# Two-layer trunk with experts: gathers that leave empty slots out, and w_down read in 8 KB runs

**Profiler page.** One profiled execution on the slowest core, in us unless ns is written; L12 is line 12 of the kernel. 1 busy time (PEld: TensorE's weight loads), 2 busy tenths in 40 slices (PEclk: granted clock), 3 DMA queues, 4 the chain that ended last, 5 costly groups with the idle time before them and its releaser, 6 DMA issues.

```text
span 1587.7 us, 22513 instructions
## 1 busy us (share of the span) xinstructions
PE 1449.7 (91%) x8621; PEld 808.5 (51%) x8683; DVE 625.4 (39%) x1257; ACT 325.2 (20%) x681; POOL 189.8 (12%) x257
## 2 busy tenths in 40 slices
PE   6999999599999989999899899996999998999996
PEld 5644654455545544554445676453554554544453
DVE  3488422433333333333324465123334323332333
ACT  1230420012111111111211365100212111211120
POOL 2424200100000000000003400001000000000000
PEclk9999999799999999999999999997999999999999
DMA  8210351689999999999900230537799999999995
GB/s 317 89 40 0 111 210 43 257 332 376 416 417 418 415 417 416 417 415 417 405 29 1 98 119 1 218 121 290 289 415 417 416 415 417 417 416 415 417 418 205
DMA packets 98535, 455.07 MB, mean 287 GB/s; under 512 B 18320, under 2 KB 19376, under 8 KB 65712
## 3 DMA queue, kind: packets, MB, share of 16 engines
q1 hardware_dynamic: 93360, 437.54, 68.5%
q0 software_dynamic: 5120, 16.78, 2.8%
HBM read 448.01 MB, written 6.29 MB: 286 GB/s over the span
## 4 chain that ended last, share of the span: by engine, by line
PE 86%; DVE 5%; issue 4%; POOL 2%; DMA 1%; ACT 1%; SPq 0%; DVEq 0%; POOLq 0%; ACTq 0%
PE ps L1365 29%; PE ps L1423 15%; PE ps L1112 12%; PE ps L1387 9%; PE ps L1189 5%; PE ps L1125 4%; PE ps L1342 2%; PE ps L1148 2%; PE ps L1135 2%; DVE x_res L997 2%; PE ps L1375 1%; PE ps L1102 1%; PE ps L1307 1%; POOL head_ss L445 1%; POOL ring L459 1%
## 5 line engine op out<-in xcount | busy, mean ns | idle before, releaser
L1365 PE MATMUL ps<-ring,buf 128*64 128x256 f32 x3904 | 451.1, 384 | 1.7 <-DVE buf L971 1.7
L1365 PEld LDWEIGHTS ps<-ring,buf 128*64 128x64 f32 x3904 | 283.0, 138 | 155.5 <-issue 37.4
L1423 PE MATMUL ps<-ring,buf 128*64 128x512 f32 x1024 | 236.6, 616 | 42.8 <-issue 42.6
L1112 PE MATMUL ps<-w_mix,buf 128*128 128x512 f32 (+3 forms) x704 | 248.3, 513 | 0.0
L1387 PE MATMUL ps<-buf 128*128 128x512 bf16 x706 | 176.0, 382 | 19.5 <-issue 9.5
L1112 PEld LDWEIGHTS ps<-w_mix,buf 128*128 128x128 f32 x704 | 133.7, 192 | 109.0 <-issue 91.2
L997 DVE TENSOR_TENSOR x_res<-x_res,ps 128x512 f32<-128x512 f32 x256 | 170.8, 687 | 39.5 <-PE ps L1387 38.4
L1423 PEld LDWEIGHTS ps<-ring,buf 128*64 128x64 f32 x1024 | 83.5, 141 | 173.8 <-issue 172.8
L981 DVE TENSOR_TENSOR buf<-buf,ps 128x256 f32<-128x256 f32 x64 | 26.9, 421 | 316.3 <-PE ps L1365 316.3
L1387 PEld LDWEIGHTS ps<-buf 128*128 128x128 bf16 x768 | 60.4, 98 | 123.5 <-DVE x_res L997 48.6
L1011 DVE SCALAR_TENSOR_TENSOR buf<-ps,gate_now,buf 128x512 f32<-128x512 f32 x64 | 48.0, 751 | 184.8 <-ACT buf L704 184.8
(11 more groups left out here) (153 smaller groups left out, 1079.0 us busy)
## 6 DMA issues: line engine op xcount, KB each, us to landing
ring<-in_w_down_dram SPq DMA_DIRECT2D x64, 2048.0 KB, 19.2
ring<-in_w_up_dram SPq DMA_DIRECT2D x62, 2048.0 KB, 24.2
ring<-in_w_gate_dram SPq DMA_DIRECT2D x60, 2048.0 KB, 23.9
w_mix<-in_w_out_dram SPq DMA_DIRECT2D x2, 4096.0 KB, 13.1
w_mix<-in_w_gate_dram SPq DMA_DIRECT2D x4, 2048.0 KB, 13.1
ring<-in_w_in_dram SPq DMA_DIRECT2D x1, 6144.0 KB, 25.5
w_mix<-in_w_in_dram SPq DMA_DIRECT2D x3, 2048.0 KB, 25.0
xn_dram<-buf SPq DMA_DIRECT2D x8, 512.0 KB, 2.6
```

Of the source, the lines that this page charges most:

```text
L1112: last = T.matmul(out, src[:, c, cols], w[:, c, lo:hi], start=c == 0, stop=c == CHUNKS - 1)
L1365: last = T.matmul(ps[CAP * hf:CAP * hf + CAP, 1 + part, 0:256], x_c, w[:, c, 256 * hf:256 * hf + 256], start=c == 0, stop=c == CHUNKS - 1)
L1423: last = T.matmul(ps[CAP * u:CAP * u + CAP, 4 + hf, :], h_c, w[u][:, c, 512 * hf:512 * hf + 512], start=c == 0, stop=c == 3)
```

**Starting point.**

- median of 3 runs: 1589.18 us (1588.46 to 1590.95)
- profiled execution: 1589.52 us, span 1587.7 us
- PE busy: 1449.7 us (91%)
- DVE, ACT, POOL busy: 625.4, 325.2, 189.8 us
- moved by DMA: 455.07 MB, mean 287 GB/s
- DMA packets: 98,535, of which under 2 KB 19,376, under 8 KB 65,712

**Reference program.**

```
D_MODEL, SEQ, N_EXPERTS, TOP_K_INNER, D_EXPERT = 1024, 512, 32, 2, 512

def hierarchical_moe(x, ...):            # x normalised
    p_group = softmax(xt @ w_rg + b_rg); pg_top, g_sel = top_k(p_group, 1)
    le_sel = (xt @ w_re[g_sel] + b_re)   # 8 experts of that group
    pe_top, e_sel = top_k(softmax(le_sel), 2)
    gates = pg_top * pe_top / sum(pe_top)
    expert_ids = g_sel * 8 + e_sel
    # for each token and each of its two experts e:
    h = silu(x @ w_gate[e]) * (x @ w_up[e])
    y += gate * (h @ w_down[e])
```

**Patch.** It does two things. A slot that no token fills gets a row number beyond the table: the tile's part of a row number is now lowered by 8192, and 8192 is added back to every slot, so that an empty one keeps 8192. The gather gets a bounds check that leaves such rows out. And w_down is read so that a partition takes two neighbouring rows of w_down in each half (8 KB together) instead of four rows 128 apart (4 KB each); h is transposed from every second column, so that its rows stand in the same order. The number of matmuls, transposes and DMA instructions stays the same.

```diff
+NOWHERE = 8192.0
...
-    put("iota_token", 2 * np.arange(PARTS)[None] + 2)
-    put("row", 2 * p[:, None] + 2)
-    put("tile_row", 2 * PARTS * np.arange(TILES)[None])
-    put("half", (p >= CAP)[:, None])
-    put("half_back", (p >= CAP)[:, None] - 2.0)
+    put("iota_token", 2 * np.arange(PARTS)[None])
+    put("row", 2 * p[:, None])
+    put("tile_row", 2 * PARTS * np.arange(TILES)[None] - NOWHERE)
+    put("slot_row", (p >= CAP)[:, None] + NOWHERE)
...
-            return halves + [a[f"w_down_{l}"][e].rearrange("(c p) n -> p c n", p=PARTS)]
+            return halves + [a[f"w_down_{l}"][e].rearrange("(h p j) n -> p h (j n)", h=2, p=PARTS)]
 
         def in_runs(part, j):
 
-            return part if j % 3 == 2 else part.rearrange("p (h j) n -> p h (j n)", h=2)
+            return part.rearrange("p (h j) n -> p h (j n)", h=2)
...
                     pool.indirect_dma_start(out=xg[u], out_offset=None, in_=xn_dram.rearrange("t (h d) -> (t h) d", h=2),
-                                            in_offset=bass.IndirectOffsetOnAxis(ap=fetch_now[:, u:u + 1], axis=0)).then_inc(s.xg_in[u], 16)
+                                            in_offset=bass.IndirectOffsetOnAxis(ap=fetch_now[:, u:u + 1], axis=0),
+                                            bounds_check=2 * TOKENS - 1, oob_is_err=False).then_inc(s.xg_in[u], 16)
...
-                    V.tensor_scalar(fetch[:, :], row_of, con("half_back"), con("half"), ALU.add, ALU.max).then_inc(s.fetch_done, 1)
+                    V.tensor_scalar(fetch[:, :], row_of, con("slot_row"), None, ALU.add).then_inc(s.fetch_done, 1)
...
-                        last = T.transpose(ps[:, 3, PARTS * j:PARTS * j + PARTS], h[:, PARTS * j:PARTS * j + PARTS], ident)
+                        last = T.transpose(ps[:, 3, PARTS * j:PARTS * j + PARTS], h.rearrange("s (p j) -> s j p", j=2)[:, j, :], ident)
```

More of the change, by code:

```diff
@@ L33 @@
 TAKEN = -3e38
+NOWHERE = 8192.0
 CONST_WIDTHS = dict(ident=128, ones=128, before=128, iota_slot=128, iota_token=128, iota_expert=32, iota_group=4,
-                    row=1, tile_row=4, half=1, half_back=1, eps_pow=2,
+                    row=1, tile_row=4, slot_row=1, eps_pow=2,
                     rope_cos=256, rope_sin=256, causal=128, strip=512)
```

**Outcome.** Change in run time: -1.4%.

The kernel takes 1567.89 us (median of 4 runs, 1567.25 to 1568.69) against 1588.88 us before (median of 4, one execution more than in the table above): 21.0 us less, ratio 0.986 with a 95% interval of 0.9849 to 0.9872. That is inside the forecast range and 2.1 us from the predicted time.

What follows compares the result with a forecast made beforehand. The prediction took the DMA engines to bound the experts of both layers. Its terms summed to 0.77 us for 25 pairs, about 19 us off, giving 1570 us, with a range of 1562 to 1581 us.

Steps and rivals of the forecast that it cites:

- That DMA sets the pace, in 25 pairs: Experts of both layers: DMA bounds 13 pairs in layer 0 and 12 in layer 1, 31.47 us each; PE needs 28.9.
- Half of the gathered bytes, priced at 0.45 us a pair: Expert gathers: 0.26 MB a pair goes, 0.6 us at 417 GB/s, counted as 0.45 if rows belong to fixed engines.
- w_down in 8 KB runs, priced at 0.32 us a pair: Experts' w_down loads: a cost per run; 4.19 MB at 422 instead of 409 GB/s takes 0.32 us less.
- The strided transposes of h, priced at 0: Experts' h transposes: strided columns leave their count and width as they are, so they cost 0.
- The way to the other side: Gathers and w_down: left-out rows cost as before, longer runs gain nothing or fall unevenly; 1593 us; slower by over 0.2%: 0.05.

**Why the prediction was right.**

**The cause.** The experts' stage is bound by DMA: a pair of experts needs 13.1 MB, which take 31.47 us under full DMA load, where TensorE needs 28.8 us. The change takes bytes and runs (contiguous pieces of one transfer) off these transfers, so it shows in full: a pair came down to 30.7 to 30.8 us, the time from the first to the last w_down issue, summed over the two layers (called the stretches below), by 20.7 us (857.63 to 836.93 us), and the kernel by 21.0 us, 1588.88 to 1567.89 us. With the empty slots left out and w_down as before (the gather part alone) the stretches fell by 11.2 us, with w_down in 8 KB runs and every slot gathered (the w_down part alone) by 7.7 us. The remaining 1.8 us of the two together are not explained; each stretch is read from one execution. The distances between single issues swing by more than that: 33.16 and 29.76 us follow each other before the change where the mean is 31.47, as the down matmuls take 8.6 to 8.8 instead of 7.09 us in some pairs; in one of these (8.56 us) the granted clock was at 0.60 and 0.55 for 4 us after a wait of 2.58 us, that is for much of the time at the lower level, 1.2 GHz.

**That DMA sets the pace, in 25 pairs.** Right. The prediction read this from a DMA share of 1.02 at 417 GB/s and from waits of PE ahead of the down matmuls, with w_down issues 31.47 us apart. Pairs get longer than TensorE's 28.8 us only from about the sixth of a layer on, but the DMA engines run full from about the third or fourth: until then they use up the lead of the first loads. After the change the first longer pair comes two pairs later, which fits. Counting the pairs by full DMA and not by visible waits gave the sum its right size: 0.77 us in 25 pairs is 19 us, and 20.7 were measured.

**Half of the gathered bytes, priced at 0.45 us a pair and not 0.63, as the filled slots crowd in low rows.** The reason holds. The figure 0.45 had no working behind it (from the fullest group of partitions, which the tokens fill to 66%, it would be 0.43), and that it came out to 0.1 us is luck: in 25 pairs it is 11.3 us, and the gather part alone gave 11.2 us in the stretches, but 12.5 us in the time of the kernel (by the ratio 10.0 to 15.4). The bytes alone would be 0.26 MB at 417 GB/s, 15 to 16 us, and that is what came out when a fixed half of the rows was left out, spread evenly over all groups of partitions (15.2 us), or the filled slots were dealt out evenly (15.8 us). (A group is four neighbouring partitions and the four that stand 32 above them, in each half of 64.) When the same tokens were crowded into few groups the two stretches fell by 2.0 us only, and when a fixed half of the rows was left out that emptied four groups of a half and left the other four full, they fell by 1.3 us. What fits all of this is that a group's rows belong to one engine, that the filled slots of an expert stand in its low rows, and that a weight part is complete only when the last engine is. With all engines loaded the traces never show fewer than 16 packets in flight from 540 to 740 us; with four groups of a half full and four empty the number fell to 8, with crowded slots to 10: some engines had run out of work while others had not. With the slots as the change leaves them no engine ran dry there, so that it gained less than the evenly dealt slots (11.2 against 15.8 us) rests on single traces.

The Trainium skill, DMA: Bandwidth & Descriptors, section The descriptor swizzle, states for a transfer to 128 partitions issued by GpSimd that engine 8 * (partition >> 6) + ((partition >> 2) & 7) writes a partition. The traces agree with this grouping for the indirect gather of 128 half rows: both arrangements that leave its first groups full gained 1.3 and 2.0 us, and those that relieve every group about evenly gained 15 us and more. The traces do not tell which engine moved a packet, so the grouping is seen by its effect only.

**w_down in 8 KB runs, priced at 0.32 us a pair.** Right: 0.32 us in 25 pairs is 8.0 us, and alone this part of the change gave 7.7 us in the stretches (5.8 us of the kernel, interval 3.8 to 7.8 us by the ratio). The stretch of w_down went from 409 to 422 GB/s, the rate of its neighbours. From three rates a cost per run can be worked out: at 384 GB/s (2 KB runs), 409 (4 KB) and 422 (8 KB), shared by 16 engines, a run of 2 KB takes 85.3 ns of an engine, 4 KB at 409 takes 160.2 ns, and 8 KB at 422 takes 310.6 ns. Each is a fixed part of about 10 ns and 75 ns for every 2 KB. This is an estimate; other queues moved a little beside each. The packets of SyncE's queue in the trace before agree: those of 2, 4 and 8 KB took 87, 161 and 313 ns each (medians).

The Trainium skill, DMA: Bandwidth & Descriptors, section Why small descriptors are slow (HBM only), states a fixed overhead per packet, with 256-byte descriptors as its example. The rates here agree with a fixed overhead and show it still at work from 4 to 8 KB, 3% of the rate.

**The strided transposes of h, priced at 0.** This step missed, by a little. Their weight loads take 198 instead of 141 ns, with the count and width unchanged. A pair that TensorE bounds takes 28.88 instead of 28.81 us, in the first five or six pairs of a layer; in the pairs that DMA bounds TensorE still waits (1.66 us where it was 2.58), so no cost is to be expected there. The rows of the h transposes, before (first) and after (ns min/median/max, of the weight load and of the matmul):

```profile
L1375 PEld LDWEIGHTS ps<-const,buf x128: 137/141/144, 317.5 to 1561.4; 128*128 128x128 f32 x128
L1375 PE MATMUL ps<-const,buf x128: 272/273/332, 317.5 to 1561.5; 128*128 128x128 f32 x128
```

```profile
L1376 PEld LDWEIGHTS ps<-const,buf x128: 193/198/219, 316.8 to 1539.7; 128*128 128x128 f32 x128
L1376 PE MATMUL ps<-const,buf x128: 272/281/389, 316.8 to 1539.9; 128*128 128x128 f32 x128
```

It could have been read from the trace before: the transposes of x, which take every fourth column, had weight loads of 211 ns there.

```profile
L1342 PEld LDWEIGHTS ps<-const,buf x256: 195/211/231, 301.2 to 1545.5; 128*128 128x128 f32 x128
```

**What was left out.** The first gather of a layer is on the chain that sets the end. In layer 0 it took 3.69 us before and 3.02 us after, in layer 1 3.58 and 2.84 us; the prediction had no term for it. It lies ahead of the first w_down issue, so the 20.7 us do not hold it. The chains of waits at the start of layer 0's experts, before (first) and after:

```profile
297.47 3.69 DMA buf<-xn_dram,fetch_now
```

```profile
297.14 3.02 DMA buf<-xn_dram,fetch_now
```

**The way to the other side.** By it, rows out of bounds would have been moved or cost the queue as much as before, and the longer runs of w_down would have gained nothing or fallen unevenly on the engines. The gathers' queue moved 8.41 MB instead of 16.78 and took 1.5% of the engines' time instead of 2.8%, so the moved bytes went and nearly all of the cost with them. The rows do stay in the list of packets, 5,120 before and after. The longer runs gained 7.7 us, so that half was wrong too. An uneven load on the engines is real, though, for the gathered rows: where those that remain fall on few engines nearly all of the gain is gone, and the kernel with the gather part alone and crowded slots took 1588.58 us against 1590.77.

**What to carry to other kernels.**

Where DMA bounds a stage, price a saving by the DMA engine that is relieved least, not by the bytes: ask which partitions still receive data, and keep the live rows from crowding in a few groups of them. Dealing them out quite evenly may give some us more; that was not shown beyond single traces, and not tried together with the longer runs. Count the stages by where the DMA share is full, not by where the compute engine is seen to wait, since a saving under full load comes back at the next wait. Runs of 8 KB are still worth having over 4 KB (7.7 us here), and a strided weight load has a price that similar transposes in the same trace already show.

**What the runs showed of the hardware that was not expected.**

A row of the gather that a bounds check leaves out keeps its place in the queue. The packets hold two neighbouring rows: 4,096 of the 5,120 packets of the gathers' queue carry 4,096 bytes each before the change. With a fixed half of the rows left out there were again 5,120, and the page counted 2,048 more packets under 512 B, one for each pair of rows left out; in the trace such a packet holds 8 bytes and takes 9 ns (median) instead of 162. With the real tokens it was 2,018, as some pairs lose only one of their rows.

Neither the mean DMA share (1.02 against 1.01 or 1.02) nor, by much, the mean rate (416 against 410 to 415 GB/s) shows that a few engines hold up the rest: the same 8.37 MB less gave 15.8 us, or 2.0 us, by the place of the rows alone. The number of packets in flight shows it, 16 or more throughout against as few as 8 or 10.
